# Half of the expert weights issued from ScalarE's queue, and another order of the last pair's tail

## What was changed

SyncE keeps the loads of the first expert of each pair (`b` = 0). The loads of the second expert (`b` = 1) of pairs 1 to 15 are issued by ScalarE, between its own operations. For pair 15, ScalarE issues three halves and two quarters of w1/w3 during `hidden` of pair 14, and then the four column slices of w2 between `turn_hidden(14)` and `ys_round(14)`. In the branch for more than 64 tokens per expert, which isn't taken here, SyncE still issues both.

In the tail of pair 15 the scatters stand in another order; the last residual sums stay in place in `x2` (no `x3`); the fifth product with the final gain (`x2g`) goes from GpSimd to VectorE. Before the experts, in the output projection, the first `turn_x2` of TensorE comes one `half` later.

```diff
             def experts(chunks):
+                of_pair = range(1 if chunks == 1 else 2)
...
-                    for b in range(2):
-                        load_steps(b, 2 + b, 0, DC // 4, DC // 2, w13_loaded[0][0])
+                    for b in of_pair:
+                        load_steps(sp, b, 2 + b, 0, DC // 4, DC // 2, w13_loaded[0][0])
...
+            def hidden_and_loads(s):
+                act.wait_ge(h_parts, s * PARTS + 3)
+                load_matrix(act, 1, s + 1, 0)
+                silu(s)
+                act.wait_ge(h_parts, s * PARTS + 5)
+                load_matrix(act, 1, s + 1, 1)
+                turn_hidden(s)
...
+                    with act.Fori(HALF_LEAD // 2, N_PAIRS // 2 - 2) as j:
+                        for n in range(2):
+                            s = j * 2 + n
+                            hidden_and_loads(s)
+                            load_any_rows(act, 1 - n, 1, s + 1)
+                            ys_round(s, 0, 2)
+                            ys_round(s, 2, 4)
...
+                    for s in (LAST - 2, LAST - 1):
+                        parts = range(PARTS - 1 if s == LAST - 1 else PARTS)
+                        for part in parts:
+                            act.wait_ge(h_parts, s * PARTS + (part + 2))
+                            load_part(act, 1, 2 * (s + 1) + 1, part)
+                            if part == 1:
+                                silu(s)
+                        if s == LAST - 1:
+                            act.wait_ge(h_parts, s * PARTS + (PARTS + 1))
+                            for first, loaded in ((DC // 2, w13_loaded[1][1]), (DC * 3 // 4, w3_last)):
+                                load_steps(act, 1, 2 * LAST + 1, 1, first, first + DC // 4, loaded)
                         turn_hidden(s)
+                        for n in range(4):
+                            load_row_columns(act, 1, s + 1, n, (s + 1) % 2, (w2_fourteenth, w2_last)[s + 2 - LAST][n])
                         ys_round(s, 0, 2)
                         ys_round(s, 2, 4)
...
-                    route(i - 1, u)
+                    first = isinstance(i, int) and i == 1 and u == 0
+                    if first:
+                        turn_x2(0, 0)
+                    else:
+                        route(i - 1, u)
...
-            turn_x2(0, 0)
             pe.wait_ge(wrt_ready, 1)
             out_pair(1)
...
-                rows(None, LAST, 1, (2, 3), w2_last)
+                rows(None, LAST, 1, (2,), w2_last)
                 tail_scatter((2, 3), 2)
+                rows(None, LAST, 1, (3,), w2_last)
                 tail_scatter((4, 5), 3)
-                tail_scatter((6, 7), 4)
+                pe.wait_ge(ys_rounded, LAST * 2 + 4)
+                for g in (6, 7):
+                    pe.wait_ge(x2_final, g - 3)
+                    scatter_high(tail_banks[g % 4], 1, *tail_groups[g])
+                pe.wait_ge(ys_ready, LAST * 2 + 1 + 4)
+                for g in (6, 7):
+                    scatter_low(tail_banks[g % 4], 1, *tail_groups[g]).then_inc(scattered, 1)
...
+            t, n = tail_groups[GAINED]
+            cols = slice(n * 512, (n + 1) * 512)
+            dve.wait_ge(fing_loaded[n], 16)
+            dve.wait_ge(x2_final, GAINED + 1)
+            dve.tensor_tensor(in_order(x2g[:, t, cols]), columns(x2, t, n), in_order(fin_g[:, cols]), ALU.mult).then_inc(x2g_ready, 1)
```

More of the change, by code:

```diff
@@ L189, in layer @@
         x2g = sb("x2g", [P, TT, D], at=AT_GATES)
-        x3 = sb("x3", [P, TT, D], at=AT_QK + 16 * KB)
         ident = sb("ident", [P, P])
@@ L396, in layer @@
         LAST_COLUMNS = 5
+        GAINED = LAST_COLUMNS - 1
         DVE_SQUARES = (0,)
@@ L423, in residual, with in_order @@
             return x_unit[:, ds((i % 2) * 2 + u, 1)].rearrange("p a t n -> p (a t) n")
+        def in_order(x):
+            return x.rearrange("p (q c) -> p c q", c=DC)
         def columns(x, t, n):
@@ L453, in passes, with load_part, load_steps, load_rows @@
                     yield c
+        def load_part(eng, b, e, part):
+            w, h = divmod(part, 2)
+            load_steps(eng, b, e, w, h * PART_K, (h + 1) * PART_K, w13_loaded[w][h])
+        def load_steps(eng, b, e, w, first, end, loaded):
+            eng.dma_start(w13[b][:, w, first:end], (w1_v, w3_v)[w][:, e, first:end]).then_inc(loaded, 16)
+        def load_rows(eng, slot, b, e):
+            eng.dma_start(w2s[slot][b][:], w2_v[:, e]).then_inc(w2_loaded[slot], 16)
+        def load_matrix(eng, b, i, w):
+            eng.dma_start(w13[b][:, w], (w1_v, w3_v)[w][:, ds(i * 2 + b, 1)]).then_inc(w13_loaded[w][0], 16)
+        def load_any_rows(eng, slot, b, i):
+            eng.dma_start(w2s[slot][b][:], w2_v[:, ds(i * 2 + b, 1)]).then_inc(w2_loaded[slot], 16)
+        def load_row_columns(eng, b, i, n, slot, loaded):
+            cols = slice(n * 512, (n + 1) * 512)
+            eng.dma_start(w2s[slot][b][:, :, cols], w2_v[:, 2 * i + b, :, cols]).then_inc(loaded, 16)
         block = ctx.enter_context(nc.Block())
@@ L515, in _ @@
                          i * PAIR_HALVES + 2 * UNIT_OUT + q)
[L517 to L528, removed]
             sp.wait_ge(y_ready, UNITS_BRANCH + 1)
             for part in range(PARTS):
-                load_part(0, 0, part)
-            load_rows(0, 0, 0)
+                load_part(sp, 0, 0, part)
+            load_rows(sp, 0, 0, 0)
             for part in range(PARTS):
                 sp.wait_ge(split, HALVES - 3 + part)
-                load_part(1, 1, part)
+                load_part(sp, 1, 1, part)
             sp.wait_ge(used, HALVES - 1)
-            load_rows(0, 1, 1)
+            load_rows(sp, 0, 1, 1)
             sp.wait_ge(used, HALVES)
-            load_rows(1, 1, 3)
+            load_rows(sp, 1, 1, 3)
             sp.wait_ge(routed, 1)
             sp.wait_ge(x2lo_ready, UNITS_OUT + 1)
-            load_rows(1, 0, 2)
+            load_rows(sp, 1, 0, 2)
             def experts(chunks):
+                of_pair = range(1 if chunks == 1 else 2)
                 def parts_done(i, part):
@@ L551, in next_hidden @@
                 def next_hidden(i):
-                    for w, w_v in enumerate((w1_v, w3_v)):
+                    for w in range(2):
                         parts_done(i, 2 * w + 1)
-                        for b in range(2):
-                            sp.dma_start(w13[b][:, w], w_v[:, ds(i * 2 + b, 1)]).then_inc(w13_loaded[w][0], 16)
+                        for b in of_pair:
+                            load_matrix(sp, b, i, w)
                 def rows_free(i):
@@ L564, in next_rows @@
                     rows_free(i)
-                    for b in range(2):
-                        load_rows(slot, b, ds(i * 2 + b, 1))
+                    for b in of_pair:
+                        load_any_rows(sp, slot, b, i)
                 sp.wait_ge(first_quarter, chunks)
-                for b in range(2):
-                    load_steps(b, 2 + b, 0, 0, DC // 4, w13_loaded[0][0])
+                for b in of_pair:
+                    load_steps(sp, b, 2 + b, 0, 0, DC // 4, w13_loaded[0][0])
                 parts_done(1, 0)
-                for b in range(2):
-                    load_steps(b, 2 + b, 0, DC // 4, DC // 2, w13_loaded[0][0])
+                for b in of_pair:
+                    load_steps(sp, b, 2 + b, 0, DC // 4, DC // 2, w13_loaded[0][0])
                 for part in range(1, PARTS):
                     parts_done(1, part)
-                    for b in range(2):
-                        load_part(b, 2 + b, part)
+                    for b in of_pair:
+                        load_part(sp, b, 2 + b, part)
                 for n in range(4):
                     sp.wait_ge(y_summed, 4 * (chunks - 1) + n + 2)
-                    cols = slice(n * 512, (n + 1) * 512)
-                    for b in range(2):
-                        sp.dma_start(w2s[0][b][:, :, cols], w2_v[:, 4 + b, :, cols]).then_inc(w2_loaded[0], 16)
+                    for b in of_pair:
+                        load_row_columns(sp, b, 2, n, 0, w2_loaded[0])
                 for i in range(2, HALF_LEAD - 1):
@@ L588, in experts @@
                     rows_free(i)
-                    load_rows(i % 2, 0, i * 2)
+                    load_rows(sp, i % 2, 0, i * 2)
                     next_hidden(i)
-                    load_rows(i % 2, 1, i * 2 + 1)
+                    if chunks > 1:
+                        load_rows(sp, i % 2, 1, i * 2 + 1)
                 with sp.Fori(NO_LEAD // 2, N_PAIRS // 2 - 1) as j:
@@ L597, in experts, with load_rows_in_columns @@
                     parts_done(LAST - 1, part)
-                    for b in range(2):
-                        load_part(b, 2 * (LAST - 1) + b, part)
+                    for b in of_pair:
+                        load_part(sp, b, 2 * (LAST - 1) + b, part)
                 rows_free(LAST - 1)
-                load_rows_in_columns(0, LAST - 1, w2_fourteenth)
+                load_rows_in_columns(of_pair, 0, LAST - 1, w2_fourteenth)
```

(114 more changed lines are left out.)

## What the kernel has to compute

```
...
hid = silu(einsum('td,edf->tef', t, w1)) * einsum('td,edf->tef', t, w3)   # D = 2048, FF = 256
hid = hid * combine[..., None]
out = einsum('tef,efd->td', hid, w2)
...
x = x + hier_moe(rms_norm(x, norm2_g), ...)
return rms_norm(x, final_g)
```

## The kernel as it stood

| what | value |
|---|---|
| median of 3 runs | 1207.65 us (1207.59 to 1207.99) |
| profiled execution: time, span | 1207.29 us, 1205.5 us |
| TensorE busy | 1173.3 us (97%) |
| VectorE, ScalarE, GpSimd busy | 58%, 31%, 4% |
| granted TensorE clock, whole span | 0.993 |
| DMA share and rate, 690 to 750 us | 0.85, 332 GB/s |
| the same, 750 to 800 us | 0.96, 369 GB/s |
| the same, 860 to 950 us | 1.01, 432 GB/s |
| the same, 1150 to 1170 us | 1.03, 422 GB/s |
| ScalarE busy, 1150 to 1170 us | 2.44 us |

### Its profile

The page is one execution under the profiler, slowest core; times in us unless marked ns, Lnnn a source line. Parts: engine busy times, 40 slices in busy tenths (PEclk is TensorE's granted clock), DMA queues, the critical chain, the costliest instruction groups (busy, mean ns, idle before and its releaser), DMA issues.

```text
span 1205.5 us, 18956 instructions
## 1 busy us (share of the span) xinstructions
PE 1173.3 (97%) x7316; PEld 886.3 (74%) x7316; DVE 700.5 (58%) x1024; ACT 379.0 (31%) x406; POOL 44.9 (4%) x53
## 2 busy tenths in 40 slices
PE   8999999999999999999999999999999999999995
PEld 8888888888888888888898888655555454545552
DVE  5778555556566767676886656444444444434445
ACT  5444433334444353543434543100101110000103
POOL 1000001001002022000000000000000000000002
PEclk9999999999999999999999999999999999999998
DMA  8665565765855555455664896999999999999996
GB/s 301 194 194 189 180 201 177 203 198 176 215 171 158 169 174 162 153 174 178 204 211 116 277 403 259 350 417 432 431 432 432 430 432 429 434 431 431 425 418 247
DMA packets 161707, 337.70 MB, mean 280 GB/s; under 512 B 13552, under 2 KB 139648, under 8 KB 148352
## 3 DMA queue, kind: packets, MB, share of 16 engines
q1 hardware_dynamic: 154544, 335.69, 75.8%
q10 hardware_dynamic: 7120, 1.42, 0.6%
HBM read 334.97 MB, written 2.12 MB: 280 GB/s over the span
## 4 chain that ended last, share of the span: by engine, by line
PE 82%; DMA 14%; DVE 1%; issue 1%; SPq 0%; ACT 0%; POOL 0%; POOLq 0%; DVEq 0%; ACTq 0%
PE ps L1056 20%; PE ps L1405 14%; DMA w_b<-in_w_dram 14%; PE ps L1086 12%; PE ps L1059 10%; PE ps L1089 6%; PE ps L1214 4%; PE ps L1437 4%; PE ps L1216 2%; PE ps L1446 2%; PE ps L1339 1%; PE ps L1447 1%; PE ps L1031 1%; PE ps L1178 0%; DMA xin<-in_x_dram 0%
## 5 line engine op out<-in xcount | busy, mean ns | idle before, releaser
L1533 DVE TENSOR_TENSOR wsplit<-wraw,wsplit 128x2048 fp32r<-128x2048 f32 x119 | 273.6, 2299 | 176.2 <-ACT wsplit L724 176.1
L724 ACT ACTIVATE wsplit<-wraw 128x2048 fp32r<-128x2048 f32 x119 | 228.1, 1917 | 368.3 <-PE ps L1059 194.1
L1056 PE MATMUL ps<-act_split,wsplit 128*128 128x512 f32 x1024 | 323.2, 397 | 0.0
L1405 PE MATMUL ps<-w_a,xe_a 128*64 128x256 f32 x960 | 219.8, 385 | 12.5 <-DMA w_b<-in_w_dram 12.2
L1059 PEld LDWEIGHTS ps<-act_split,wsplit 128*128 128x128 f32 x1024 | 192.4, 188 | 45.4
L1405 PE MATMUL ps<-w_b,xe_b 128*64 128x256 f32 x960 | 219.9, 385 | 0.0
L1405 PEld LDWEIGHTS ps<-w_a,xe_a 128*64 128x64 f32 x960 | 129.8, 138 | 98.1 <-DMA w_b<-in_w_dram 21.0
L1059 PE MATMUL ps<-act_split,wsplit 128*128 128x256 f32 x1024 | 201.3, 278 | 0.0
L1086 PE MATMUL ps<-wsplit,act_split 128*128 128x512 f32 x608 | 191.9, 397 | 0.0
L1056 PEld LDWEIGHTS ps<-act_split,wsplit 128*128 128x128 f32 x1024 | 156.4, 189 | 0.9 <-issue 0.4
L1089 PEld LDWEIGHTS ps<-wsplit,act_split 128*128 128x128 f32 x608 | 114.2, 188 | 26.9
(11 more groups left out here) (315 smaller groups left out, 1127.3 us busy)
## 6 DMA issues: line engine op xcount, KB each, us to landing
wraw<-in_w_in_dram SPq DMA_DIRECT2D x88, 1024.0 KB, 5.1
w_a<-in_w_dram SPq DMA_DIRECT2D x37, 2048.0 KB, 15.4
w_b<-in_w_dram SPq DMA_DIRECT2D x37, 2048.0 KB, 19.5
wraw<-in_w_out_dram SPq DMA_DIRECT2D x16, 1024.0 KB, 6.5
w_a<-in_w_dram SPq DMA_DIRECT2D x14, 1024.0 KB, 12.7
w_b<-in_w_dram SPq DMA_DIRECT2D x14, 1024.0 KB, 15.1
wraw<-in_w_branch_m_dram SPq DMA_DIRECT2D x8, 1024.0 KB, 5.1
wraw<-in_w_branch_a_dram SPq DMA_DIRECT2D x8, 1024.0 KB, 5.2
```

Of the source, the lines that this page charges most:

```text
L724: act.activation(wsplit[:, q % 2, :, 0], wraw[:, q % RAW], ACT.Copy).then_inc(rounded, 1)
L1056: pe.matmul(banks[b], w[:, k, 0, b * P:(b + 1) * P], act_of(q, k), start=first and k == 0, stop=False)
L1405: last = pe.matmul(ps[b * SLOTS:(b + 1) * SLOTS, 2 * w, 0:FF], operands[b][:, k], w13[b][:, w, k], start=k == 0, stop=k == DC - 1)
L1533: dve.tensor_tensor(wsplit[:, q % 2, :, 1], wraw[:, q % RAW], wsplit[:, q % 2, :, 0].bitcast(F32), ALU.subtract).then_inc(split, 1)
```

## Forecast, written ahead of the run

The prediction took the DMA engines, always busy from 800 us at about 431 GB/s, as the bound. A ScalarE hold delaying pair 15 by 8 us, less 1.8 us of gains, gave about +6 us: 1213.8 us, range 1204.5 to 1219.

## On the chip

Run time went up by 0.96%.

The changed kernel takes 1220.4 us (median of five runs, 1218.63 to 1221.07) against 1207.65 us. The ratio over all runs is 1.0096, with a 95% interval of 1.0085 to 1.0108 (that of the two medians is 1.0106). It is slower by about 1%. The profiled execution has a span of 1219.2 us, 13.7 us more than before.

A forecast was written before the change was run, and what follows sets the result against it.

The forecast's parts named there:

- the mechanism: Before pair 14's rounding: ScalarE, held issuing w2 slices, rounds late, and TensorE needs that before `hidden` of pair 15.
- What fills the queue: At weight-load issues: a queue holds about 1280 pieces; ScalarE's would get 1664, so its fourth slice waits until 1165.5 to 1169.5 us.
- The strongest way to the other side: At pair 15's slices: ScalarE's half-loaded queue takes them without a hold; about 1205.5 us; chance of faster 0.29.
- the forecast's own sum: Whole kernel: 8 us of delay less 1.8 us of gains, about +6 us; the gains alone were 1.8 us.
- the size of the delay of pair 15's start: At `hidden` of pair 15: start moves from 1162.42 to about 1168.5 to 1172.5 us, 6 to 10 us later, say 8.
- A second queue has little to give: Weight stream from 800 us: DMA engines always busy at about 431 GB/s, same bytes, so it ends no earlier.
- The gains: Output projection and tail: the 0.8 us `turn_x2` wait goes, and reordered scatters and GpSimd's moved product save perhaps 1 us.
- The hold one pair earlier: At pair 13: the same hold of ScalarE ends at about 1135 us and is nearly hidden.

## Review

### Why the prediction was right in direction and too small

**The main cause.** The kernel became slower because ScalarE was held 14.86 us issuing the last four weight slices ahead of a rounding that TensorE needs; TensorE waited 10.3 us for it and then ran at about half its clock for a while. With only those four issues moved behind the rounding, the kernel took 1208.39 us where the kernel before took 1208.42 beside it (ratio 0.9995, interval 0.9985 to 1.0004). This was forecast as the mechanism, and held.

**What fills the queue.** The forecast was that an issue waits while the issuer's own queue holds about 1280 pieces of loads, worked out from SyncE's issues. A column slice of w2 is 256 pieces of 2 KB, a half or quarter matrix of w1 or w3 is 128. ScalarE's three halves, two quarters and four slices are 1664 pieces, 384 too many: by the estimate the third slice waits for one half matrix to leave and the fourth for two more. The trace has 0.57, 0.63, 5.77 and 7.78 us for the four. With ScalarE's queue empty the same four slices went in 2.62 us.

It is not bytes that count: as one load of 128 large pieces behind the same loads, the same bytes went in 0.34 us. Nor is it the number of loads alone: in the kernel before SyncE's queue took an issue in 0.43 us with ten loads not yet landed, and ScalarE's third slice was held with eight. But 1280 is no constant. Counted from the DMA packets of the traces, ScalarE's queue held 1265 and 1317 pieces when its third and fourth slice got through, the slice included; SyncE's queue in the kernel before took an issue in 0.43 us that brought it to 1503, and later stood at 1688. What sets the room exactly stays open.

**The strongest way to the other side,** that ScalarE's half-loaded queue takes the slices without a hold, did not happen: the hold was 14.86 us. The time given for it, 1205.5 us, should also have been 1205.85 by the forecast's own sum (1207.65 less 1.8).

**The step that failed: the size of the delay of pair 15's start.** It was put at 6 to 10 us, "say 8", and measured 13.28 (1162.42 to 1175.70 us). Three things were missing. First, the moment at which ScalarE comes free was given as 1165.5 to 1169.5 us and the middle of it was used, though 384 pieces are three halves and so the late end. Second, the whole stream was taken to stand where it stood before; by pair 14 it was already 2.16 us later, and ScalarE came free at 1171.24 us, close to the late end plus that shift. The second queue is not shown as the cause of the shift: with every load on SyncE and only the rest of the change, the same copy of pair 14 also came 1.32 us later (1154.13 against 1152.81). Third, the clock wasn't counted at all: in the stretch behind the 10.3 us wait the granted clock was 0.58, the two scatters took 2.07 us where the kernel with the slices moved took 1.15, and the first half of the last hidden product 5.64 where it took 3.60. That is about 3 us, 0.9 ahead of the start of pair 15's `hidden` and 2 behind it.

The forecast sum was +6.2 us and the span grew by 13.70: 5.28 of the difference is the later start of pair 15, 1.88 its `hidden` at the lower clock, and 0.34 the gains, put at 1.8 us and measured at 1.46.

**"A second queue has little to give."** Right, and a little too kind. Without the hold the kernel with two queues was level with the kernel before, while the rest of the change alone was 0.2% faster (1206.75 us against 1208.42; ratio 0.998, 0.997 to 0.9989). So issuing half of the loads from ScalarE cost about 0.15%. From 950 to 1050 us the DMA engines moved 425 or 426 GB/s in the traces with half of all these loads on ScalarE, and 431 in the kernel before and with the tail alone; from 1050 to 1120 us all of them moved 431. Whether that stretch is the cost was not settled.

**The gains.** The new order of the tail was put at 1 us and brought 1.46 to 1.55: the last rows to the end take 22.94 us instead of 24.40, although GpSimd's last product on the chain (1.60 us) is no shorter. The 0.8 us wait in the output projection was counted as a gain and brought nothing: the wait went, another of 0.5 us came, and with the tail and this reorder alone pair 0 was no earlier (its hidden values were copied at 766.98 us against 766.89).

**The hold one pair earlier.** It was forecast as nearly hidden, and was: four issues took 7.44 us and the rounding behind them started at 1137.08 us instead of 1131.46 (1.7 us of that was there ahead of the issues), but TensorE had other work and shows no wait for it there.

### What to carry to other kernels

In these traces an issue of a load stands in the order of the engine that issues it and is held when that engine's own queue is full: 14.86 us for four slices behind five other loads, 2.62 us for the same four in an empty queue. Before giving loads to an engine that also computes, count the pieces ahead of them, not the bytes. Put such issues behind the last operation that someone waits for: the same four issues cost 12 us in front of a rounding (1220.4 us) and nothing behind it (1208.39). When a wait stops TensorE, look at the granted clock behind it and add what a lower clock costs: here 10.3 us of waiting cost about 3 us more.

### What the runs showed of the hardware that was not expected

- A queue's room is its own: beside a SyncE queue whose four slices took 18.02 us to issue, four slices went into ScalarE's empty queue in 2.62 us. The Trainium skill ("DMA: Bandwidth & Descriptors", Issuing engines are not separate DMA queues) says that issuing from several engines saves only the time to initiate, which is usually small beside the transfer; here initiating took 14.86 us of ScalarE in the changed kernel, so the measurement decides.
- A TensorE wait of only 2.6 us was enough to lose the clock: with the last four slices as one load, TensorE was busy for 5.0 of 7.6 us with that wait at the end; the granted clock of the next 6.8 us was 0.55, and the next 16 matmuls took 6.67 us instead of 3.68. Behind the 10.3 us wait of the changed kernel the lower clock cost about the same, 3 us.
- Slices that go through an empty queue overtake weights that are needed sooner: in the kernel before with only pair 15's four slices moved to ScalarE, TensorE waited 4.9 us for the loads in SyncE's queue, where it had waited 0.2.
